# A mixture-of-experts kernel: down projection in split float32, Silu, a ranked order of experts and gate/up split two ahead

## The edit

- The down weights are split into high and low parts as well (ScalarE, VectorE), and so is the transposed hidden block; each float32 matmul of the down projection becomes three fp32r matmuls. One raw buffer for down is left instead of two.
- ScalarE computes Silu at once instead of a sigmoid, and VectorE multiplies once instead of twice.
- The router ranks the experts by their number of rows. Expert 0 stays first; after it small and large ones alternate. Each engine reads the expert's number from a list.
- Gate and up are split two experts ahead instead of one, into the same two pairs of buffers. SyncE issues the loads of down for the next expert first, then gate and up for the one after.
- On PE the two blocks' gate/up products now run one after the other, before the first transposes of the hidden block. VectorE scales the last half block of the result in ScalarE's place. The last norm's weight is loaded in the output stage.

```diff
+            own.did(dve.tensor_copy(count[:], C[:, 0:E]))
             own.wait()
-            own.did(dve.tensor_reduce(top[:, 0:1], count[:], AX.X, ALU.max))
-            own.did(dve.tensor_copy(keep["fill"][:, 0:E], count[:]))
+            own.did(dve.tensor_reduce(top[:, 0:1], count[0:1, :], AX.X, ALU.max))
+            own.did(dve.tensor_tensor(key[:], count[:], ident[:, 0:E], ALU.mult))
             own.wait()
+            own.did(dve.tensor_reduce(mine[:, 0:1], key[:], AX.X, ALU.add))
+            own.wait()
+
+            own.did(dve.scalar_tensor_tensor(out=key[:], in0=count[:], scalar=float(E), in1=iota_e, op0=ALU.mult,
+                                             op1=ALU.subtract))
+            own.did(dve.scalar_tensor_tensor(out=mine[:, 1:2], in0=mine[:, 0:1], scalar=float(E), in1=number[:, 0:1],
+                                             op0=ALU.mult, op1=ALU.subtract))
+            own.wait()
+            own.did(dve.tensor_scalar(count[:], key[:], mine[:, 1:2], None, ALU.is_gt))
+            own.wait()
+            own.did(dve.tensor_reduce(mine[:, 2:3], count[:, 1:E], AX.X, ALU.add))
...
+            own.did(dve.tensor_scalar(mine[:, 3:4], mine[:, 2:3], E / 2 - 0.5, None, ALU.is_gt))
+            own.wait()
+            own.did(dve.tensor_scalar(mine[:, 4:5], mine[:, 3:4], -4.0, 2.0, ALU.mult, ALU.add))
+            own.wait()
+            own.did(dve.tensor_tensor(mine[:, 4:5], mine[:, 4:5], mine[:, 2:3], ALU.mult))
+            own.wait()
+            own.did(dve.scalar_tensor_tensor(out=mine[:, 5:6], in0=mine[:, 3:4], scalar=2.0 * E - 1.0, in1=mine[:, 4:5],
+                                             op0=ALU.mult, op1=ALU.add))
+            own.wait()
+            dve.tensor_scalar(key[:], iota_e, mine[:, 5:6], None, ALU.is_equal).then_inc(placed, 1)
+            dve.wait_ge(count_done, TILES + 2)
+            own.did(dve.tensor_copy(keep["order"][:, 0:E], C[0:1, 0:E]))
+            own.did(dve.tensor_copy(keep["order"][:, E:E + 2], C[0:1, 0:2]))
+            own.did(dve.tensor_copy(keep["fill"][:, 0:E], C[0:1, E:2 * E]))
...
-            def load(e, m, par):
-
-                for name in "gu":
-                    for h in range(2):
-                        sp.wait_ge(lo_set[name], 2 * m + h + 1)
-                        sp.dma_start(part_of(keep, "raw", name, 0, h), expert_weights(a, name, e, h)).then_inc(
+            def load(e, m):
+
+                for h in range(2):
+                    sp.wait_ge(lo_set["d"], 2 * m + h + 1)
+                    sp.dma_start(part_of(keep, "raw", "d", 0, h), expert_weights(a, "d", e[0], h)).then_inc(
+                        ld["d"][h], 16)
+
+                for h in range(2):
+                    for name in "gu":
+                        sp.wait_ge(lo_set[name], 2 * m + h + 3)
+                        sp.dma_start(part_of(keep, "raw", name, 0, h), expert_weights(a, name, e[1], h)).then_inc(
                             ld[name][h], 16)
-
-                for h in range(2):
-                    sp.wait_ge(y_done[1], 2 * m + 1)
-                    sp.dma_start(part_of(keep, "raw", "d", 1 - par, h), expert_weights(a, "d", e, h)).then_inc(
-                        ld["d"][h], 16)
...
+            second = expert_at(sp, 1)
+            for h in range(2):
+                for name in "gu":
+                    sp.wait_ge(lo_set[name], h + 1)
+                    sp.dma_start(part_of(keep, "raw", name, 0, h), expert_weights(a, name, second, h)).then_inc(
+                        ld[name][h], 16)
             n_rounds = sp.value_load(rounds[0:1, 0:1], min_val=1, max_val=ROUNDS)
             with sp.Fori(0, n_rounds) as r:
-                with sp.Fori(0, E // 2 - 1) as i:
+                with sp.Fori(0, E // 2) as i:
                     for par in range(2):
-                        e = sp.snap(2 * i + par + 1)
-                        load(e, r * E + 2 * i + par, par)
+                        load([expert_at(sp, 2 * i + par + ahead) for ahead in (1, 2)], r * E + 2 * i + par)
                         gate(2 * i + par)
-                for n in (E - 2, E - 1):
-                    load((n + 1) % E, r * E + n, n % 2)
-                    gate(n)
...
-            def down(b, m, par, half, counts):
+            def down(b, m, half, counts):
                 n = BLK[b]
-                pe.wait_ge(h_ev[b], m + 2)
+                pe.wait_ge(h_lo_ev[b], m + 2)
                 pe.wait_ge(y_ev[half], 2 * m + b + 1)
                 cols = slice(half * 512, (half + 1) * 512)
                 for f in range(FC):
                     if b == 0 and half == 0:
-                        pe.wait_ge(ld["d"][f], 16 * m + 16)
-                    ins = pe.matmul(Y[half][0:n, :], hT[b][:, f, :], raw_d[par][:, f, cols], start=f == 0, stop=f == FC - 1)
+                        pe.wait_ge(lo_set["d"], 2 * m + f + 1)
+                    ins = three(Y[half][0:n, :], (hT_hi[b][:, f, :], hT_lo[b][:, f, :]),
+                                (hi_d[:, f, cols], lo_d[:, f, cols]), f == 0, f == FC - 1)
                 ins.then_inc(y_done[half], counts)
 
             def two_blocks(m, par):
+                transposes(1, m)
                 gate_up(0, m, par)
-                transposes(1, m)
+                gate_up(1, m, par)
+                h_transposes(0, m)
                 transposes(0, m + 1)
-                h_transposes(0, m)
-                gate_up(1, m, par)
-                down(0, m, par, 0, 1)
+                down(0, m, 0, 1)
                 h_transposes(1, m)
-                down(0, m, par, 1, 1)
-                down(1, m, par, 0, 1)
-                down(1, m, par, 1, 1)
+                down(0, m, 1, 1)
+                down(1, m, 0, 1)
+                down(1, m, 1, 1)
 
             def one_block(m, par):
 
@@ -1431,12 +1495,12 @@
                 pe.sem_inc(gu_done[1], 1)
                 pe.sem_inc(h_tr[1], 1)
                 gate_up(0, m, par)
+                h_transposes(0, m)
                 transposes(0, m + 1)
-                h_transposes(0, m)
-                down(0, m, par, 0, 2)
-                down(0, m, par, 1, 2)
-
...
-            def sigmoid(b, m):
+            def gate(b, m):
                 act.wait_ge(gu_done[b], m + 1)
                 act.wait_ge(h_ready[b], m + 1)
                 if b:
-                    act.wait_ge(h_ev[b], m + 1)
-                act.activation(sig[b][0:BLK[b], :], GU[b][0:BLK[b], 0:FE], ACT.Sigmoid).then_inc(sig_ready[b], 1)
+                    act.wait_ge(h_lo_ev[b], m + 1)
+                act.activation(silu[b][0:BLK[b], :], GU[b][0:BLK[b], 0:FE], ACT.Silu).then_inc(silu_ready[b], 1)
 
             def h_high(b, m):
                 n = BLK[b]
                 act.wait_ge(h_tr[b], m + 1)
                 if b:
                     act.wait_ge(h_ready[b], m + 2)
-                act.activation(hT[b][:].rearrange("p f q -> p (f q)"), GU[b][:, 0:FC * n], ACT.Copy).then_inc(h_ev[b], 1)
-
-            def weighted(b, m, half):
-
-                act.wait_ge(y_done[half], 2 * m + b + 1 + half)
+                act.activation(hT_hi[b][:].rearrange("p f q -> p (f q)"), GU[b][:, 0:FC * n], ACT.Copy).then_inc(
+                    h_hi_ev[b], 1)
+
+            def weighted(b, m, half, col):
+
+                act.wait_ge(y_done[half], 2 * m + b + 2)
                 if half == 0:
                     act.wait_ge(y_st[b], 16 * m + 16)
-                act.sem_inc(act_passed, 1)
+                act.sem_inc(passed, 1)
                 act.activation(y[b][0:BLK[b], half * 512:(half + 1) * 512], Y[half][0:BLK[b], :], ACT.Copy,
-                               scale=w_t[0:BLK[b], b, bass.ds(m, 1)]).then_inc(y_ev[half], 1)
-
-            def pair(m, par):
-                for name in "gu":
-                    for h in range(2):
-                        split_hi(act, keep, name, m + 1, 1 - par, h)
-                sigmoid(0, m)
+                               scale=w_t[0:BLK[b], b, bass.ds(col, 1)]).then_inc(y_ev[half], 1)
+
+            def down_high(m, h):
+                act.wait_ge(y_done[1], 2 * m + 1)
+                split_hi(act, keep, "d", m, 0, h)
+
+            def pair(m, par, r, i):
+                col = column(act, r, 2 * i + par)
                 x_high(1, m)
+                gate(0, m)
+                down_high(m, 0)
+                gate(1, m)
+                h_high(0, m)
+                down_high(m, 1)
                 x_high(0, m + 1)
-                h_high(0, m)
-                sigmoid(1, m)
-                weighted(0, m, 0)
+                split_hi(act, keep, "g", m + 2, par, 0)
+                weighted(0, m, 0, col)
                 h_high(1, m)
-                weighted(0, m, 1)
-                weighted(1, m, 0)
-                weighted(1, m, 1)
+                split_hi(act, keep, "u", m + 2, par, 0)
+                weighted(0, m, 1, col)
+                split_hi(act, keep, "g", m + 2, par, 1)
+                weighted(1, m, 0, col)
+                split_hi(act, keep, "u", m + 2, par, 1)
 
```

(152 more changed lines are left out.)

37 lines of the change are left out of this document (20 added, 17 removed).

## What the kernel has to compute

```python
def swiglu(x, w_gate, w_up, w_down):
    return (jax.nn.silu(x @ w_gate) * (x @ w_up)) @ w_down
...
    counts = jnp.bincount(flat_e, length=N_EXPERTS).astype(jnp.int32)
...
    def body(acc, blk):
        tok, w, e = blk
        xb = x_pad[tok]
        yb = swiglu(xb, w_gate[e], w_up[e], w_down[e]) * w[:, None]
        return acc.at[tok].add(yb), None
```

## The kernel as it stood

| | before |
|---|---|
| time, median of three runs | 1889.63 us |
| time of the profiled execution | 1890.4 us |
| its span | 1888.6 us |
| PE busy | 1721.7 us (91%) |
| DVE busy | 968.7 us (51%) |
| ACT busy | 794.5 us (42%) |
| PE busy in the stretch 620 to 1700 us | 1007.62 of 1080 us |
| ACT, DVE busy in that stretch | 599.99, 532.27 us |
| share of the DMA engines, moved, in that stretch | 0.76, 263 GB/s |
| granted PE clock in that stretch | 0.98 |

### Profiler output for the unedited kernel

One profiled execution on the slowest core, in us unless ns is written; L12 is line 12 of the kernel. 1 busy time (PEld: TensorE's weight loads), 2 busy tenths in 40 slices (PEclk: granted clock), 3 DMA queues, 4 the chain that ended last, 5 costly groups with the idle time before them and its releaser, 6 DMA issues. The chain is left out here.

```text
span 1888.6 us, 24985 instructions
## 1 busy us (share of the span) xinstructions
PE 1721.7 (91%) x7154; PEld 1077.1 (57%) x7155; DVE 968.7 (51%) x1594; ACT 794.5 (42%) x1480; POOL 559.5 (30%) x742
## 2 busy tenths in 40 slices
PE   6999999987986699999999998999999999879887
PEld 4666666544774465666566655566666566544343
DVE  3333343314997354555455446445455354637994
ACT  2222222212331355666555547455565555743222
POOL 0000011000655232333323224233233233424551
PEclk9999999987998799999999999999999999989899
DMA  9200000021111787788777669768688676958761
GB/s 362 101 0 0 0 0 0 15 97 47 68 67 52 258 297 252 272 282 310 248 259 258 231 226 317 241 237 288 223 295 289 228 270 225 325 207 335 284 201 39
DMA packets 124129, 363.76 MB, mean 193 GB/s; under 512 B 29078, under 2 KB 44374, under 8 KB 121501
## 3 DMA queue, kind: packets, MB, share of 16 engines
q1 hardware_dynamic: 88021, 290.85, 44.3%
q0 software_dynamic: 35760, 72.49, 10.8%
q10 hardware_dynamic: 320, 0.07, 0.0%
HBM read 334.52 MB, written 71.91 MB: 215 GB/s over the span
## 5 line engine op out<-in xcount | busy, mean ns | idle before, releaser
L1413 PE MATMUL Y<-raw_d,hT 128*128 128x512 f32 (+1 forms) x768 | 351.4, 601 | 19.7 <-ACT hT L1473 19.7
L198 DVE TENSOR_TENSOR lo_gu<-raw_g,hi_gu 128x1024 fp32r<-128x1024 f32 x130 | 153.5, 1220 | 364.7 <-ACT hi_gu L191 297.0
L1371 PE MATMUL GU<-hi_gu,x_hi 128*128 128x512 f32 (+1 forms) x768 | 322.0, 419 | 5.9 <-issue 4.2
L1371 PE MATMUL GU<-hi_gu,x_lo 128*128 128x512 f32 (+1 forms) x768 | 304.8, 397 | 0.0
L1371 PE MATMUL GU<-lo_gu,x_hi 128*128 128x512 f32 (+1 forms) x768 | 304.2, 396 | 0.0
L1332 POOL DMA_INDIRECT y_dram<-y,to_row x128 | 131.3, 1026 | 470.1 <-ACT y L1481 352.2
L1481 ACT ACTIVATE y<-Y,w_t 128x512 f32<-128x512 f32 (+1 forms) x256 | 168.3, 683 | 237.0 <-PE Y L1413 232.0
L1413 PEld LDWEIGHTS Y<-raw_d,hT 128*128 128x128 f32 (+1 forms) x768 | 131.9, 178 | 178.6 <-issue 167.1
L1321 POOL DMA_INDIRECT rows<-rows_dram,from_row x131 | 160.0, 1221 | 109.1 <-POOL from_row L1319 79.3
L1371 PEld LDWEIGHTS GU<-hi_gu,x_hi 128*128 128x128 f32 (+1 forms) x768 | 136.7, 178 | 77.5 <-issue 39.5
L1371 PEld LDWEIGHTS GU<-lo_gu,x_hi 128*128 128x128 f32 (+1 forms) x768 | 135.9, 177 | 47.1 <-issue 9.3
(11 more groups left out here) (224 smaller groups left out, 2090.8 us busy)
## 6 DMA issues: line engine op xcount, KB each, us to landing
raw_g<-in_w_exp_gate SPq DMA_DIRECT2D x130, 512.0 KB, 6.0
raw_u<-in_w_exp_up SPq DMA_DIRECT2D x130, 512.0 KB, 6.3
raw_d<-in_w_exp_down SPq DMA_DIRECT2D x130, 512.0 KB, 4.4
yk<-y_dram SPq DMA_DIRECT2D x16, 2048.0 KB, 12.3
rows_dram<-row SPq DMA_DIRECT2D x9, 512.0 KB, 2.7
h_dram<-resid SPq DMA_DIRECT2D x9, 512.0 KB, 2.7
res<-h_dram SPq DMA_DIRECT2D x9, 512.0 KB, 4.6
w_big<-in_w_in SPq DMA_DIRECT2D x2, 2048.0 KB, 12.2
```

Source lines behind the costliest of these rows:

```text
L198: dve.tensor_tensor(part_of(keep, "lo", m, par, h), part_of(keep, "raw", m, par, h), part_of(keep, "hi", m, par, h).bitcast(F32), ALU.subt ...
L1371: ins = pe.matmul(out, lhs[x], rhs[w], start=first and i == 0, stop=last and i == 2)
L1413: ins = pe.matmul(Y[half][0:n, :], hT[b][:, f, :], raw_d[par][:, f, cols], start=f == 0, stop=f == FC - 1)
```

## A guess before measuring

PE bounds the expert stage before; after, the order of the lists decides: some 340 us more for 32 pairs, PE's saving included, and about 5 for the ranking, taken as 310 in all. Predicted 2200 us, range 2040 to 2310.

## Timing with the edit

The kernel now needs 30.8% more time.

The kernel after takes 2473.02 us, the median of four runs (2466.14 to 2478.78), against 1889.72 us before: 1.3084 times the time, with a 95% interval of 1.3053 to 1.3115. That is 583 us slower, the way that was forecast, but outside the range.

A forecast was written before the change was run, and what follows sets the result against it.

The forecast's parts named there:

- the forecast of 43.4 us for two experts: Expert stage: loads and splits in series make two experts take 43.4 us instead of 32.7, some 340 us more for 32 pairs.
- The discount: Expert stage: loads with less beside them should land sooner, each us giving back about 64 us; 310 us taken in all.
- The sum: Whole kernel: some 340 us more for 32 pairs, PE's saving included, plus about 5 us for the ranking.
- The saving on PE: Down projection: three fp32r matmuls for one float32 make 0.69 instead of 0.86 us; 384 of them save some 65 us.
- The rival that named the other side: Expert stage: loads land early enough that ScalarE never waits, PE stays the bound, about 1835 us; chance of faster 0.08.

## Afterwards

### Why the prediction was right in its cause and wrong in its size

The prediction was that the kernel gets slower, 2200 us with a range of 2040 to 2310. It took 2473.02 us.

**The main cause is the place of the gate and up loads in SyncE's list, and it was named.** The prediction said: the gate load of expert m+2 is issued only after both down loads of m+1, these wait for the split of down of m in the middle of expert m, and still in expert m ScalarE wants that gate load ahead of what PE needs. With these loads put in front of the down loads, and nothing else changed, the kernel takes 1945.15 us: 528 of the 583 us are gone. With down issued ahead of gate and up in the kernel before and nothing else of the change, it takes 2566.85 us instead of 1889.82. ScalarE's wait for the gate weights was 0.6 us before, 425.5 us after and is absent with the loads in front. The Trainium skill, "DMA: Bandwidth & Descriptors", section "Rules for kernel authors", advises to issue a load early, compute, and wait on its semaphore late; the traces agree: the half of gate that is issued and split first took 5.5 us (median, expert stage) from issue to landing before and 5.1 us after, about the same, and only the time of its issue turned ScalarE's 0.6 us of waiting into 425.5.

**What failed is the forecast of 43.4 us for two experts, and most of it is the price of TensorE's matmuls behind a wait.** Two experts, a large one with two blocks of rows and a small one with one, take 50.8 us (1625.6 us for 32 pairs); that is 237 of the 273 us between the forecast and the measured time. The forecast counted from the end of an expert's gate/up products. Beside it the means of the 31 stretches in the trace from one large expert's such end to the next one's:

| us after the end of gate/up | forecast | measured |
|---|---|---|
| large expert: the first gate load lands | 8 | 8.8 |
| PE starts on its second hidden block | 10.8 | 11.4 |
| PE has done the down products of that block | 13.7 | 16.4 |
| the next small expert's gate/up ends | 19.4 | 22.6 |
| small expert: the first gate load lands | 9.5 | 10.6 |
| PE starts on the next large expert's second block | 18.7 | 20.6 |
| PE has done the gate/up products of that block | 24 | 28.5 |

The stretches have a mean of 51.1 us, 7.7 more than the forecast:

- The clock of TensorE, which the sum did not have, is the largest part. The down products of the second block take 5.0 us where the forecast had 2.9, and the gate/up products of the second block 8.0 where it had 5.3: 4.8 us of the 7.7. With the loads early the same two groups take 3.0 and 5.8 us. They are the groups that stand behind PE's two waits, of 5.2 to 9.3 us. The granted clock was 0.86 between 700 and 1600 us and 1.00 before, that is, parts of the stretch ran at 1.2 instead of 2.4 GHz. Of the distances between starts that can be counted within these groups, 342 of 768 in gate/up and 285 of 348 in down are about 0.43 us, and the others about 0.23. In sum PE is busy for 1094.4 us in the stage, and for 966.3 us with the loads early: 128 us, or 4.0 us for two experts. With the loads early the granted clock between 700 and 1600 us is 1.00: the clock is a consequence of the waits, not a cause beside them.
- The first gate loads landed later than forecast, in large and small experts together by 1.8 us.
- From the landing in the small expert to PE's start on the next large one's second block it took 10.0 us where the forecast had 9.2. One of two table loads stands in this stretch: ScalarE loads an activation table twice for every two experts, 1.28 us each, where the kernel before did none in this stage, and the forecast had neither. The first is between the last split and the copy that the next large expert's second block needs, 41 us in 32 pairs. ScalarE's wait for the up load (82.8 us in all, 1.3 for an expert) is in the stretch too, so its other steps were priced too high. The Trainium skill, "ScalarE: Activation LUTs", section "What ACT_TABLE_LOAD costs", gives about 1283 ns for the load, and the trace agrees (mean 1283 ns); it adds a drain of about 1380 ns for every switch to a different set, and the trace shows none here: the load at 1045.93 us began 0.02 us after the last split had ended, and the copy behind it began at 1047.22.
- The remaining 0.3 us are not taken apart.

The PE rows of the kernel after, in the stretch 640 to 2300 us, by shape (busy, mean ns, idle before) show the clock in the means and the waits behind the bar; 128\*84 are the second blocks, whose gate/up products had a mean of about 396 ns before:

```profile
L1434 PE MATMUL GU<-hi_gu,x_hi 128*128 128x512 f32 x506 | 205.9, 407 | 9.2 <-DVE lo_gu L201 6.9 <-issue 2.3
...
L1434 PE MATMUL GU<-hi_gu,x_hi 128*84 128x512 f32 x256 | 131.6, 514 | 233.3 <-issue 233.3
...
L1434 PE MATMUL Y<-hi_d,hT_hi 128*84 128x512 f32 x128 | 79.0, 617 | 189.9 <-DVE hT_lo L1599 188.7 <-ACT y L1546 1.3
```

and the table loads stand in the ScalarE rows in order of time, between the last split of an expert and the next one's first block:

```profile
1044.86 1.05 ACT L194 ACTIVATE hi_gu<-raw_u 128x1024 fp32r<-128x1024 f32 x1
1045.93 1.28 ACT L1522 ACT_TABLE_LOAD   x1
1047.22 0.79 ACT L1522 ACTIVATE x_hi<-T 128x336 fp32r<-128x336 f32 x2
1048.03 1.28 ACT L1530 ACT_TABLE_LOAD   x1
1049.33 0.38 ACT L1530 ACTIVATE silu<-GU 128x256 f32<-128x256 f32 x1
```

**The discount had no ground.** The sum came to about 345 us with the ranking, and 310 were taken because loads with less beside them should land sooner. The sum itself already had the load that counts at about 4.7 us (issued at 3.3, landed at 8), and it took 5.1 us (median), little less than the 5.5 us before. (The median of all gate loads rose from 6.0 to 8.3 us, but that is the second halves, at 9.0 us, for which ScalarE waits some 13 us in the whole stage.) So there was nothing to give back, and these 35 us are the rest of what the forecast was short of. The 5 us for the ranking were too much: the first product of the stage starts at 634.8 instead of 633.6 us.

**The saving on PE was less than half of the forecast, and new waits outweighed it.** The prediction gave 65 us for three fp32r matmuls at 0.23 us in place of one float32 at 0.86. The pace is as said (1414.54, 1414.77 us for two starts in the down projection), but it holds only where nothing interrupts it: a matmul ahead of a wait shows its whole 0.40 us. With the loads early, waits for the split parts come between the down products 125 times (64 for the low part of the hidden block, 61 for that of the down weights), where before 32 for the hidden block did. So PE is busy for 966.3 us in the stage with the loads early and for 995.0 us before: 29 us saved, not 65. Its idle time in the stage went from 52.3 to 133.0 us, 81 us more, and 81 less 29 is the 52 us by which the stage is longer. With the loads early PE stood 40.4 us for the low part of the hidden block, 28.0 for the low part of the down weights, 29.8 for the hidden block, 16.2 for the low part of gate and up and 17.5 ahead of gate/up products without a named releaser; before it was 25.1 for the hidden block, 19.7 for its copy and 4.2 ahead of gate/up. Where the 55 us of the kernel with early loads stand is thus shown, but not which part of the change they would leave with: the run that was to show it, with down not split, brought a wait of its own and took 1976.36 us, so whether the split pays by itself is open.

**The rival that named the other side** (the loads land early enough that ScalarE never waits, about 1835 us) did not occur, and in the kernel with the loads in front, where ScalarE's waits for gate are gone, the time was 1945.15 us and not 1835.

### What to carry to other kernels

An issuing queue works in order, so a load behind another load also inherits that one's wait. For each load, look up where in the consumers' lists the wait ahead of it is satisfied, and where the loaded data is used: if both lie in the same turn of the loop, splitting "two ahead" buys nothing, and the load's whole time is on the path. When a forecast holds waits of several us on TensorE, price the matmuls behind them at the lower clock too.

### What the runs showed that I had not expected

- The expert stage at a granted clock of 0.86 although the core does nothing but wait longer: waits of 5 to 9 us are followed by some ten matmuls that start 0.43 us apart instead of 0.23. In the kernel before with late loads it was 0.80.
- Table loads of 1.28 us appear twice for every two experts, at the first copy and the first Silu of a pair and not at the others, though copies and Silu alternate throughout. Taking Silu out removed all of them and yet made the kernel 22 us slower.
- The order of sizes is worth 38 us with early loads and minus 17 us with late ones.
